# A feed-forward layer in seven-product form: other sign form of the weight sums, sums in PSUM, six plain pairs

**Profile.** How to read it: one execution, slowest core, us unless ns; L and a number is a source line. 1 busy time by engine, 2 the same in 40 slices (tenths; PEclk the granted TensorE clock), 3 DMA queues, 4 the chain that set the end, 5 groups by cost and what they waited for, 6 DMA issues and landing times.

```text
span 2935.3 us, 35173 instructions
## 1 busy us (share of the span) xinstructions
PE 2835.4 (97%) x13911; PEld 2359.3 (80%) x13911; DVE 1420.3 (48%) x2023; ACT 1296.7 (44%) x1886; POOL 1465.5 (50%) x809
## 2 busy tenths in 40 slices
PE   9999999999999999999999998899999999899998
PEld 7877788888888877888888887778888788688886
DVE  6767426513541683651353266733423374583571
ACT  6556445423432865442343345443233454453452
POOL 5435545444444785544444477154444531575663
PEclk9999999999999999999999998999999999899999
DMA  4211223323332222332323241123332240232322
GB/s 144 87 58 52 78 86 94 101 94 101 94 100 87 90 81 92 93 101 94 100 94 101 79 122 44 30 93 94 92 106 86 96 110 23 72 94 79 102 80 78
DMA packets 88899, 256.88 MB, mean 88 GB/s; under 512 B 17440, under 2 KB 22688, under 8 KB 88736
## 3 DMA queue, kind: packets, MB, share of 16 engines
q1 hardware_dynamic: 77600, 252.14, 27.7%
q10 hardware_dynamic: 11136, 2.49, 0.5%
HBM read 248.30 MB, written 2.10 MB: 85 GB/s over the span
## 4 chain that ended last, share of the span: by engine, by line
PE 82%; DVE 9%; ACT 4%; issue 3%; DMA 1%; POOL 0%; SPq 0%; DVEq 0%; POOLq 0%; ACTq 0%
PE bank L439 21%; PE bank L441 21%; PE bank L440 21%; PE bank L471 1%; PE bank L476 1%; PE bank L472 1%; DVE sx L2073 1%; PE bank L1829 1%; PE bank L1831 1%; PE bank L1830 1%; PE bank L997 1%; PE bank L995 1%; PE bank L996 1%; ACT whi L384 1%; DVE bank L1369 1%
## 5 line engine op out<-in xcount | busy, mean ns | idle before, releaser
L3338 POOL TENSOR_TENSOR wlo<-raw,whi 128x1024 fp32r<-128x1024 f32 (+3 forms) x439 | 1004.3, 2290 | 1236.9 <-ACT whi L384 1229.7
L384 ACT ACTIVATE whi<-raw 128x1024 fp32r<-128x1024 f32 (+2 forms) x494 | 486.9, 991 | 943.1 <-DMA raw<-in_f_up 402.0
L439 PE MATMUL bank<-h_hi,whi 128*128 128x512 f32 x1920 | 753.6, 392 | 15.9 <-POOL wlo L2001 13.7
L441 PE MATMUL bank<-h_hi,wlo 128*128 128x512 f32 x1920 | 748.1, 390 | 0.0
L440 PE MATMUL bank<-h_lo,whi 128*128 128x512 f32 x1920 | 748.0, 390 | 0.0
L439 PEld LDWEIGHTS bank<-h_hi,whi 128*128 128x128 f32 x1920 | 361.1, 188 | 94.9 <-issue 16.5
L440 PEld LDWEIGHTS bank<-h_lo,whi 128*128 128x128 f32 x1920 | 361.2, 188 | 76.6 <-issue 2.2
L441 PEld LDWEIGHTS bank<-h_hi,wlo 128*128 128x128 f32 x1920 | 361.0, 188 | 75.4
L439 PE MATMUL bank<-act_hi,whi 128*128 128x512 f32 x688 | 267.8, 389 | 0.0
L441 PE MATMUL bank<-act_hi,wlo 128*128 128x512 f32 x688 | 267.7, 389 | 0.0
L440 PE MATMUL bank<-act_lo,whi 128*128 128x512 f32 x688 | 267.7, 389 | 0.0
(11 more groups left out here) (592 smaller groups left out, 5213.8 us busy)
## 6 DMA issues: line engine op xcount, KB each, us to landing
raw<-in_f_up SPq DMA_DIRECT2D x216, 512.0 KB, 3.5
raw<-in_f_dn SPq DMA_DIRECT2D x64, 512.0 KB, 3.5
raw<-in_f_dn SPq DMA_DIRECT2D x32, 384.0 KB, 3.0
raw<-in_ssd_xbc SPq DMA_DIRECT2D x22, 512.0 KB, 3.6
raw<-in_lru_in SPq DMA_DIRECT2D x20, 512.0 KB, 3.6
raw<-in_ev_in SPq DMA_DIRECT2D x20, 512.0 KB, 3.4
raw<-in_f_dn SPq DMA_DIRECT2D x32, 320.0 KB, 2.9
raw<-in_ssd_z SPq DMA_DIRECT2D x16, 512.0 KB, 3.6
```

Of the source, the lines that this page charges most:

```text
L384: act.activation(whi[:, s, first:WIDTH[u]], raw[:, s, first:WIDTH[u]], ACT.Copy).then_inc(hi_done, 1)
L439: pe.matmul(out, wh, hi, start=kt == 0, stop=False)
L441: last = pe.matmul(out, wl, hi, start=False, stop=kt == n - 1)
L3338: pool.tensor_tensor(wlo[:, s, 0:n], raw[:, s, 0:n], whi[:, s, 0:n].bitcast(F32), ALU.subtract)\
```

**Starting point.**

| | before |
|---|---|
| time, median of 3 runs | 2937.86 us (2937.18 to 2941.05) |
| profiled execution, its own time | 2937.0 us |
| its span in the trace | 2935.3 us |
| TensorE (PE) busy | 2835.4 us, 97% |
| VectorE (DVE) busy | 1420.3 us, 48% |
| ScalarE (ACT) busy | 1296.7 us, 44% |
| GpSimd (POOL) busy | 1465.5 us, 50% |
| granted TensorE clock, mean of the span | 0.984 |

**Reference program.**

```python
def conv_ffn_2(hn, w_in, conv_w, conv_b, w_out):
    a, u = jnp.split(hn @ w_in, 2, axis=-1)
    a = lax.conv_general_dilated(a, conv_w[:, None, :], window_strides=(1,),
                                 padding=[(CONV_W - 1, 0)],
                                 dimension_numbers=('NWC', 'WIO', 'NWC'),
                                 feature_group_count=D_FF_2) + conv_b
    return (jax.nn.silu(a) * u) @ w_out
...
    for layer in range(DEPTH):
        ...
        h = h + conv_ffn_2(rmsnorm_2(h, norm_ffn_g[layer]), ffn_w_in[layer], ffn_conv_w[layer],
                         ffn_conv_b[layer], ffn_w_out[layer])
    return rmsnorm_2(h, final_norm_g)
```

**Modification.** The number of plain pairs goes from four to six. The sign form of the scheme changes, so that two of the four sums of weight blocks are differences with the same block; one VectorE instruction of 1024 columns writes both into PSUM banks 6 and 7, which are otherwise not used in this layer. The last two sums go to SBUF as before. VectorE now computes the low parts of the two sums in PSUM (two instructions of 512 columns), where GpSimd computed the low part of one 1024-column tile; GpSimd starts a pair's lows once the four sums of that pair are there. The preparation of the token operands is spread over the first two plain pairs on VectorE, ScalarE and GpSimd. The last pair's closing product is issued after the first block of the down projection. The order in the loops of ScalarE and VectorE changes, and the second down projection uses banks 2 to 5.

```diff
-         "uqn": (4, 5, 0, 2, 1, 3),
+         "uqn": (4, 5, 0, 2, 1, 3), "f3_dn1": (2, 3, 4, 5),
...
-        bank = [ctx.enter_context(nc.psum_tensor(f"bank{b}", [P, T], F32)) for b in range(8)]
+        bank = [ctx.enter_context(nc.psum_tensor(f"bank{b}", [P, T], F32)) for b in range(6)]
+        s_bank = ctx.enter_context(nc.psum_tensor("bank67", [P, 2, T], F32))
+        bank += [s_bank[:, 0, :], s_bank[:, 1, :]]
...
+            PLAIN = 6
...
+                s_ulo.wait(pe, n + 1)
                 r_u2.wait(pe, n + 1)
-                r_z.wait(pe, n + 1)
-                s_ylo.wait(pe, n + 1)
...
+                self.product(pe, self.xy(a, j)[0], sx_hi[q][:, 512:1024], sx_lo[q][:, 512:1024], self.t(1), False)                    .then_inc(m_p5.sem, 1)
...
                 up.pe_start(pe, 2 * j + 1)
-                s_xlo.wait(pe, n + 1)
-                self.product(pe, d, sx_hi[q][:, 0:512], sx_lo[q][:, 0:512], self.t(3), True)
+                s_vlo.wait(pe, n + 1)
+                self.product(pe, d, sx_hi[q][:, 0:512], sx_lo[q][:, 0:512], self.t(3), True).then_inc(m_p7.sem, 1)
                 up.pe_start(pe, 2 * j)
                 w(pe, split_done, u + 1)
-                self.product(pe, x, whi[:, g, 0:512], wlo[:, g, 0:512], self.b(0), True).then_inc(m_p1.sem, 1)
...
-                r_copy.wait(pe, n + 1)
+                r_p7.wait(pe, n + 1)
                 self.product(pe, d, whi[:, v, 512:1024], wlo[:, v, 512:1024], self.t(4), False).then_inc(done, 1)
+                s_ylo.wait(pe, n + 1)
+                self.product(pe, z, sy_hi[q][:, 512:1024], sy_lo[q][:, 512:1024], self.b(2), False)
                 r_p1.wait(pe, n + 1)
-                self.product(pe, x, sx_hi[q][:, 512:1024], sx_lo[q][:, 512:1024], self.t(2), False).then_inc(m_p6.sem, 1)
-                s_ylo.wait(pe, n + 1)
-                self.product(pe, z, sy_hi[q][:, 0:512], sy_lo[q][:, 0:512], self.b(2), False).then_inc(m_p3.sem, 1)
+                self.product(pe, x, sy_hi[q][:, 0:512], sy_lo[q][:, 0:512], self.t(2), False).then_inc(m_p6.sem, 1)
...
+                    def ready(kt):
+                        if kt == 1:
+                            self.p5(pe, a, self.pairs[a] - 1)
+                        up.freed(pe, 2 * kt + 1)
+
                     for t in range(KD):
-                        dn.pe_tile(pe, t, lambda kt: (st_act_hi[:, kt, :], st_act_lo[:, kt, :]),
-                                   (lambda kt: up.freed(pe, 2 * kt + 1)) if t == 0 else None)
+                        dn.pe_tile(pe, t, lambda kt: (st_act_hi[:, kt, :], st_act_lo[:, kt, :]), ready if t == 0 else None)
...
+                self.act_v(act, 0, self.PLAIN)
+                self.act_uu(act, 0, self.PLAIN)
+                self.act_y(act, 0, self.PLAIN)
                 for a in range(2):
                     up, dn = self.up[a], self.dn[a]
-                    if a == 0:
-                        self.act_sx(act, 0, self.PLAIN + 1)
-                    for j in range(self.first(a), self.pairs[a]):
-                        if j > self.first(a):
+                    first, last = self.first(a), self.pairs[a] - 1
+                    for j in range(first, last + 1):
+                        if j > first:
                             self.act_u2(act, a, j - 1)
+                        if j >= 2 and j - 2 >= first - 1:
+                            self.act_gate(act, a, j - 2)
+                        if j < last:
+                            self.act_v(act, a, j + 1)
+                            u = self.highs(u, up.u0 + 2 * j + 4)
+                            self.act_y(act, a, j + 1)
+                        self.act_p7(act, a, j)
+                        if j >= 2 and j - 2 >= first - 1:
+                            self.act_out(act, a, j - 2)
+                        self.act_p1(act, a, j)
                         u = self.highs(u, up.u0 + 2 * j + RING)
-                        self.act_p1(act, a, j)
-                        self.act_p7(act, a, j)
+                        if j < last:
+                            self.act_uu(act, a, j + 1)
                         if j:
                             self.act_tap(act, a, j - 1)
...
-                g, v = u % RING, (u + 1) % RING
-                s_xhi.wait(pool, n + 1)
+                g, v = self.units(a, j)
                 s_four.wait(pool, n + 1)
-                pool.tensor_tensor(sx_lo[q][:], sx[q][:], sx_hi[q][:].bitcast(F32), ALU.subtract).then_inc(s_xlo.sem, 1)
                 pool.wait_ge(hi_done, u + 1)
...
+                self.lows(pool, u, u0 + RING)
+                for k in range(7):
+                    t_hi.wait(pool, 7 * self.t0 + k + 1)
+                    if k >= 3:
+                        t_raw.wait(pool, 4 * self.t0 + (0, 0, 0, 3, 3, 4, 4)[k])
+                    pool.tensor_tensor(lo[k], src[k], hi[k].bitcast(F32), ALU.subtract).then_inc(t_lo.sem, 1)
+                    self.lows(pool, u0 + RING + k, u0 + RING + k + 1)
...
             def sums(self, dve, a, j):
                 n, q, u = self.n(a, j), self.slot(a, j), self.up[a].u0 + 2 * j
-                g, v = u % RING, (u + 1) % RING
+                g, v = self.units(a, j)
                 landed(dve, u)
                 landed(dve, u + 1)
+                s_vlo.wait(dve, n)
+                s_ulo.wait(dve, n)
+                raw_h = raw[:].rearrange("p r (h c) -> p (r h) c", h=2)
+                rows = raw_h[:, 2 * g:2 * v + 2:3, :] if g < v else raw_h[:, 2 * v + 1:2 * g + 1:2 * g - 2 * v - 1, :]
+                dve.tensor_tensor(s_bank[:], rows, raw_h[:, 2 * v:2 * v + 1, :].broadcast_to((P, 2, 512)),
+                                  ALU.subtract).then_inc(s_uv.sem, 1)
                 if q < 2:
                     self.up[0].tile_ready(dve, 2 * self.PLAIN - 1)
                 if n - self.s0 >= 3:
                     m_p6.wait(dve, n - 1)
-                dve.tensor_tensor(sx[q][:, 0:512], raw[:, g, 0:512], raw[:, v, 0:512], ALU.subtract).then_inc(s_diff.sem, 1)
-                s_diff.wait(dve, n + 1)
-                dve.tensor_tensor(sx[q][:, 512:1024], raw[:, v, 512:1024], sx[q][:, 0:512], ALU.subtract).then_inc(s_two.sem, 1)
-                if n - self.s0 >= 3:
-                    m_p3.wait(dve, n - 1)
+                s_uv.wait(dve, n + 1)
+                dve.tensor_tensor(sy[q][:, 0:512], s_bank[:, 1 - self.v_place(a, j), :], raw[:, g, 0:512], ALU.add)                    .then_inc(s_two.sem, 1)
                 s_two.wait(dve, n + 1)
-                dve.tensor_tensor(sy[q][:, 0:512], raw[:, g, 512:1024], sx[q][:, 512:1024], ALU.subtract).then_inc(s_four.sem, 1)
...
+                dve.tensor_tensor(sy[q][:, 512:1024], raw[:, g, 512:1024], sy[q][:, 0:512], ALU.subtract)                    .then_inc(s_four.sem, 1)
+
+            def low_v(self, dve, a, j):
+                n, q = self.n(a, j), self.slot(a, j)
+                s_vhi.wait(dve, n + 1)
+                dve.tensor_tensor(sx_lo[q][:, 0:512], s_bank[:, self.v_place(a, j), :], sx_hi[q][:, 0:512].bitcast(F32),
+                                  ALU.subtract).then_inc(s_vlo.sem, 1)
+
+            def low_u(self, dve, a, j):
+                n, q = self.n(a, j), self.slot(a, j)
+                s_uhi.wait(dve, n + 1)
+                dve.tensor_tensor(sx_lo[q][:, 512:1024], s_bank[:, 1 - self.v_place(a, j), :],
+                                  sx_hi[q][:, 512:1024].bitcast(F32), ALU.subtract).then_inc(s_ulo.sem, 1)
...
             def dve(self, dve, after=None, between=None):
-                self.dve_operands(dve)
+                self.norm.stat.inverse_ready(dve)
                 for j in range(self.PLAIN - 1):
                     self.plain_scaled(dve, j)
                     if j:
                         self.low(dve, 0, j - 1)
+                    if j == 0:
+                        self.scaled_x(dve, 0, 4)
+                    if j == 1:
+                        self.token_sum(dve, 1)
                     self.conv(dve, 0, j)
+                    if j == 0:
+                        self.scaled_x(dve, 4, KD)
+                    if j == 1:
+                        self.token_sum(dve, 2)
                     self.gated(dve, 0, j)
-                    if j == self.PLAIN - 3:
+                    if j == 0:
+                        self.token_sum(dve, 0)
+                    if j == 1:
+                        self.token_sum(dve, 3)
+                    if j == self.PLAIN - 2:
                         self.sums(dve, 0, self.PLAIN)
-                        self.last_sum(dve, 0, self.PLAIN)
-                self.plain_scaled(dve, self.PLAIN - 1)
-                self.sums(dve, 0, self.PLAIN + 1)
+                self.low_v(dve, 0, self.PLAIN)
+                self.low_u(dve, 0, self.PLAIN)
...
+                    first, last = self.first(a), self.pairs[a] - 1
+                    if a == 0:
+                        self.plain_scaled(dve, self.PLAIN - 1)
+                        self.low(dve, 0, self.PLAIN - 2)
```

(146 more changed lines are left out.)

91 lines of the change are left out of this document (40 added, 51 removed).

**Outcome.** New time over old: 0.9861, so faster.

The changed kernel takes 2898.2 us (2897.8 to 2898.6), against 2938.9 us for the kernel before: a ratio of 0.9861, with a 95% interval of 0.9844 to 0.9878, or 40.6 us less. The profiled execution took 2898.2 us, its span is 2896.4 us.

The account below looks back on a forecast made before the run. The prediction took VectorE to pace the old seven-product pair and TensorE the new one. Savings of 21 (pairs) + 1.5 (plain pairs) + 12 (start) + 3 (ends) = 37 us take 2938 to 2901 us, range 2891 to 2918 us.

Parts of the forecast that it names:

- The steady pair: Seven-product pairs of the last FFN: 11.63 us becomes 10.3 us with TensorE pacing; sixteen pairs save 1.3 each, 21 us.
- VectorE paces it: Steady seven-product pair before the change: VectorE sets its 11.63 us, of which TensorE is busy 10.56.
- The double sum: VectorE's 1024-column sum in a steady pair: about 1.2 us, with GpSimd held until the sums are done.
- The rival that was named: Steady pair: double sum meets GpSimd, over 4 us; with two lows, pair 14 us; near 2962 us; slower, chance 0.03.
- The start: Last FFN, 2535 to 2577 us: token-operand preparation placed between the first two pairs' work hides behind matmuls, saving about 12 us.
- Two pairs turned plain: Last FFN: two seven-product pairs become plain at 10.9 us each, saving 0.7 each, 1.5 us.
- The ends: Closing product moves behind down projection's first block, ScalarE copies earlier: 2 us at most at each of two ends, 3 counted.

**Why the prediction was right in its sum, and where its mechanism failed.**

The forecast was 2901 us, between 2891 and 2918 us; the time is 2898.2 us. Point by point:

**The steady pair, forecast from 11.63 to 10.3 us: right in direction, 10.08 us measured.** Sixteen pairs at 1.55 us less are 24.8 us, where 21 were counted. This is the main cause of the 40.6 us. That TensorE would pace the new pair was right. The reason given, "VectorE paces it", was wrong. VectorE was busy only 9.5 of the 11.63 us. What paced the pair was a ring between GpSimd and VectorE: a sum by VectorE waited for GpSimd's instruction and ended 0.55 us after it, ScalarE's copy of a high part followed, and GpSimd stood until it was there. GpSimd worked 8.49 us and stood 3.13 us of each pair. Three runs show it. With only ScalarE's copies made earlier, VectorE was free sooner and the pair stayed at 11.62 us (2934.3 us in all): a sum's record grew by the time gained. With one low part moved from GpSimd to VectorE, VectorE had 1.22 us more to do and the pair fell to 10.82 us (2929.3 us). With both, it was 10.65 us (2922.5 us), and both sums again ended 0.55 us after a GpSimd instruction. The change cuts more out of the ring: all sums of a pair are made in one go before GpSimd starts, none comes between its low parts, and it waits for neither the high nor the low part of the first two sums. GpSimd then has 4.0 us to spare, VectorE 2.1, and the pair ends on TensorE's 84 matmuls. That these further steps bring the last 0.57 us, from 10.65 to 10.08, is read from the traces; none was tried alone.

**The double sum, forecast at 1.2 us: 1.23 us.** Keeping GpSimd away from it was counted as what frees VectorE. It was not needed for that: with GpSimd's last low part held back until the next sums, so that the two engines met again, one sum grew by 1.26 us, and the pair stayed at 10.08 us and the kernel at 2898.2 us. What the meeting cost came out of VectorE's slack. In the changed kernel itself the double sum met a GpSimd instruction that had begun first in three of the sixteen pairs, and took up to 3.23 us; the pairs behind them kept 10.08 us. The rival that was named, a pair of 14 us from such a meeting, lies far off.

**The start, forecast at 12 us: 9.9 us.** The stretch to the first seven-product matmul grew by 11.9 us for two more plain pairs, which alone are 21.8 us at 10.9 each. The reason given was that VectorE prepares the token operands before it scales the first plain pair, and that TensorE can run only three pairs ahead. The origin was right; the path was longer. VectorE's last token sum was followed by ScalarE's copies, and these by GpSimd's low part of the sixth weight unit, for which TensorE stood 13.7 us after five units, two and a half pairs. VectorE's preparation put back in one piece ahead of the plain pairs cost 4.7 us, on one wait of 9.3 us for the same low part. By difference some 5 of the 9.9 us are left for the new orders of ScalarE and GpSimd, which were not tried alone. With four plain pairs instead of six the changed kernel took 5.7 us more: TensorE stood 6.7 us for the first sums of weight blocks, which VectorE made late and partly in wait for GpSimd.

**Two pairs turned plain, forecast to save 1.5 us in pace.** Against 11.63 us they do (0.7 each). Against the 10.08 us of the new form they cost 1.6 us, and are worth having only for the start.

**The ends, forecast at 3 us.** Taking 24.8, 1.5 and 9.9 us from the 40.8 us by which the layer is shorter in the traces leaves 4.6 us for the ends and the first pairs. The wait of 3.9 us ahead of the second down projection is gone; one of 1.9 us behind its first blocks has come. Whether the other banks of that projection or the moved closing product did this was not tried.

So the step that failed is the first one, which engine sets the pair. The sum held because the change relieves the ring and VectorE alike, and because both give way to the same floor, TensorE's. That part was luck, and so was the closeness of the sum: the pairs gave 3.8 us and the ends 1.6 us more than counted, the start 2.1 us less.

**What to carry to other kernels.**

When two engines hand work to each other, look for a ring before naming the busiest one: follow a wait of a steady round back, instruction by instruction, and see whether it leads to the same engine one round earlier with no slack on the way. Adding an engine's work and its waits does not tell it, as they make up the round for every engine: in the changed pair GpSimd's 6.04 us of work and 4.0 us of waits on VectorE are 10.08 us too, and TensorE paces it. A VectorE instruction whose record is longer than that of its like may be waiting inside it; compare its end with the end of GpSimd's instruction. Moving one instruction out of the ring, even onto the engine that looks busier, tells the two readings apart in one run.

**What the runs showed of the hardware.**

- A VectorE instruction with two SBUF operands that starts under a GpSimd instruction ended 0.55 us after it, whatever its start: records of 1.48, 2.43 and 2.66 us for 512 columns. The wait is counted as busy time, so VectorE's busy time in a pair rose from 9.5 to 10.5 us with the same work. With one operand in PSUM the record stayed at 0.69 us. The 1024-column double sum with two SBUF operands and its result in PSUM waits as well: it ended 1.09 us after GpSimd and took 3.23 us instead of 1.23 us.
- It works the other way too: where the double sum had begun 0.23 us earlier, GpSimd's instruction took 3.25 instead of 2.40 us. The Trainium skill, "SBUF — State Buffer", section "SBUF: two separate sides", has this as the rule that whoever starts first keeps the port pair. The run agrees in kind; the 0.85 us are somewhat less than the 1.0 us of overlap.
- Between 2535 and 2577 us the granted clock was 0.80 in the kernel before, where TensorE stood still for 14 of the 42 us, and 0.96 in the changed kernel, where it stood for 4. Behind its wait of 13.7 us TensorE worked at a granted clock of 0.50 (1.2 GHz) from 2560.0 to 2565.2 us: twelve 512-column matmuls followed one another after 0.43 instead of 0.227 us, 2.4 us more. In the changed kernel six did, behind a wait of 2.2 us, 1.2 us more. So some 1.2 us of what the start gave back are clock.
- A 256-column matmul followed the last one after 0.12 us, a 512-column one after 0.227 us: half the columns cost 53% of the time, so that 84 short matmuls take 10.08 us and 48 long ones 10.9 us.
